# Gated delta rule in a decoder step: inverses turned by TensorE's transpose mode, decay sums made once, row operands spread by DMA

### What does this kernel compute?

```python
G = jnp.cumsum(g, axis=-1)                       # g: log decay per token, within a chunk
decay = jnp.exp(jnp.where(causal, G[..., :, None] - G[..., None, :], -jnp.inf))
kk = jnp.einsum('bhncd,bhnsd->bhncs', k, k)
m = jnp.where(strict, kk * decay * beta[..., :, None], 0.0)
a_mat = m + jnp.eye(C)                            # unit lower triangular
rhs = jnp.concatenate([v * beta[..., None], k * (beta * jnp.exp(G))[..., None]], axis=-1)
sol = lax.linalg.triangular_solve(a_mat, rhs, left_side=True, lower=True, unit_diagonal=True)
u, w = sol[..., :dv], sol[..., dv:]
qk = jnp.einsum('bhncd,bhnsd->bhncs', q, k) * decay
q_dec, k_dec = q * jnp.exp(G)[..., None], k * jnp.exp(G[..., -1:] - G)[..., None]
# per chunk: v_new = u - w S;  o = q_dec S + qk v_new;  S = S * exp(G_last) + k_dec^T v_new
```

### What was edited?

The running sums of the decay are made once for all chunks: in the middle of unit (1, 0) four matmuls multiply `gb_tok` with the triangular matrices (`gate_sums`) into free columns of bank 2, VectorE copies them out into `gcum` and `gend`, and later one matmul (`gate_rows`) turns `gcum` into rows. GpSimd's queue writes these rows and `betaT` to DRAM, and then loads, per unit and pair, one row of running sums and one of beta to all 128 partitions (`CUM`, `BETA`, `row_load`). `dn_cum`, `dn_inputs`, `sel`, `gbt`, `gsc` and `ekd` go; keys, values and queries are read straight from `QKV`. `BETA` shares its place with `VB`, and `CUM` with `TM`, so a load waits for the last reader of the pair before.

The identity products on whole chunks become `pe.transpose` (`turn`); the sample chunk keeps matmuls for it. The inverse `TM` isn't updated by a product of its own any more: after each level but the last, TensorE turns `TTR` and ScalarE evacuates it into `TM` (`dn_level_r`, `dn_evac_t`). The product with the identity in level 0 goes. The first decay of `KBG` and `QD` moves behind the start of the inversion. The fills keep their number (27 per pair), with new places r.

The semaphores of the three norms are merged into one set with running counts; `sel` in the constants is replaced by zeros of the same size. The core of the diff:

```diff
-        KST, VST, GBC, DIFF, DT, EXPG, KB, KBG, QD, MT, QKT, KDEC = range(12)
-        X, VN, TM, BT, RES, TTR, VB = VST, VST, GBC, DIFF, DIFF, DT, KB
+        BETA, X, CUM, DIFF, DT, EXPG, KB, KBG, QD, MT, QKT, KDEC = range(12)
+        VN, TM, BT, RES, TTR, VB = X, CUM, DIFF, DIFF, DT, BETA
         G_PAIR = [("c0", 2), ("c1", 1), ("p0", 2), ("p1", 2)]
-        for l in range(LEVELS):
-            G_PAIR += [(f"x{l}0", 1), (f"x{l}1", 0), (f"t{l}0", 0), (f"t{l}1", 1)]
+        G_PAIR += [("r00", 2), ("r01", 0)]
+        for l in range(1, LEVELS):
+            G_PAIR += [(f"x{l}0", 1), (f"x{l}1", 0), (f"t{l}0", 0), (f"t{l}1", 0 if l < LEVELS - 1 else 1)]
+            if l < LEVELS - 1:
+                G_PAIR += [(f"r{l}0", 1), (f"r{l}1", 0)]
...
+            pool.wait_ge(ab_v, 4)
+            pool.dma_start(row_dram[0].rearrange("t h c -> (t h) c"), cumT[:, :]).then_inc(row_out, 16)
+            pool.dma_start(row_dram[1, 0:NT].rearrange("t h c -> h t c"),
+                           betaT[:, 0:SEQ].rearrange("h (t c) -> h t c", t=NT)).then_inc(row_out, 16)
...
+            def row_load(u, kind, slot, t, w):
+                pool.dma_start(dnh(u, slot, w), row_dram[kind, t, :, 0:w].unsqueeze(0).broadcast_to([P, H, w])
+                               ).then_inc(row_in[u], 16)
+            for i in range(NPAIR + 1):
+                units, w = ((0, 1), P) if i < NPAIR else ((0,), TS)
+                for u in units:
+                    if i:
+                        pool.wait_ge(dn_x, 2 * (LEVELS - 1) * i + u - 1)
+                    row_load(u, 0, CUM, 2 * i + u, w)
+                for u in units:
+                    if i:
+                        pool.wait_ge(dn_r, 2 * i + u - 1)
+                    row_load(u, 1, BETA, 2 * i + u, w)
...
+            def dn_evac_t(u, n, w):
+                act.wait_ge(dn_tr, n)
+                act.activation(dnh(u, TM, w, w), bank(3 * u + 1, w, w), ACT.Copy).then_inc(dn_tm, 1)
...
+            def gate_sums():
+                pe.wait_ge(ab_v, 2)
+                pe.wait_ge(free_q, 5)
+                for at_col, name in ((TH, "upto"), (TH + 48, "after")):
+                    pe.matmul(PS[:, 2, at_col:at_col + H * NT].rearrange("p (t c) -> p t c", c=H), const(name),
+                              gb_tok[:, 0:NT, 0:H], start=True, stop=True)
+                    mm = pe.matmul(PS[0:TS, 2, at_col + H * NT:at_col + H * NT + H], const(name + "_s", TS)[:, 0:TS],
+                                   gb_tok[0:TS, NT, 0:H], start=True, stop=True)
+                mm.then_inc(ab_p, 1)
+                first_sums()
...
+            def turn(out, src, w):
+                if w < P:
+                    return mm4(out, src, lambda h: const("ident"))
+                for h in range(H):
+                    ins = pe.transpose(out(h), src(h), const("ident"))
+                return ins
...
             def dn_pairs(u, n, w, cols):
                 pe.wait_ge(dn_d, n)
-                kst = dnh(u, KST, w)
-                mm4(lambda h: bank(3 * u + 1, w, w)[:, h, :], lambda h: kst[:, h, :], lambda h: dnh(u, KB, w)[:, h, :])
-                mm4(lambda h: bank(3 * u + 2, w, w)[:, h, :], lambda h: kst[:, h, :], lambda h: QKV[:, h, cols])
-                mm4(lambda h: bank(3 * u, P, w)[:, h, :], lambda h: dnh(u, VST, w)[:, h, :], lambda h: const("ident"))
+                mm4(lambda h: bank(3 * u + 1, w, w)[:, h, :], lambda h: QKV[:, H + h, cols], lambda h: dnh(u, KB, w)[:, h, :])
+                mm4(lambda h: bank(3 * u + 2, w, w)[:, h, :], lambda h: QKV[:, H + h, cols], lambda h: QKV[:, h, cols]
+                    ).then_inc(dn_e, 1)
+                pe.wait_ge(dn_os, n)
+                turn(lambda h: bank(3 * u, P, w)[:, h, :], lambda h: QKV[:, 2 * H + h, cols], w)
...
-                mm4(lambda h: bank(6, P, w)[:, h, :], lambda h: kst[:, h, :], lambda h: const("ident")
-                    ).then_inc(dn_e, 1)
+                turn(lambda h: bank(6, P, w)[:, h, :], lambda h: QKV[:, H + h, cols], w).then_inc(dn_kv, 1)
...
+            def dn_level_r(u, w, ready):
+                pe.wait_ge(dn_t, ready)
...
+                    turn(lambda h: bank(3 * u + 1)[:, h, :], lambda h: dnh(u, TTR)[:, h, :], w).then_inc(dn_tr, 1)
...
-                if not last:
-                    mm4(lambda h: bank(3 * u + 1, w, w)[:, h, :], lambda h: tt[:, h, :], lambda h: x[:, h, :])
                 mm4(lambda h: bank(3 * u + 2, w, w)[:, h, :], lambda h: x[:, h, :], lambda h: tt[:, h, :]
                     ).then_inc(dn_tt, 1)
...
+            def dn_keys(u, i, w, cols):
+                dve.wait_ge(row_in[u], 32 * i + 32)
+                dve.tensor_tensor(dnh(u, KB, w), QKV[:, H:2 * H, cols], dnh(u, BETA, w), ALU.mult).then_inc(dn_d, 1)
...
             def dn_update(u, n, w, l, last, sfx):
                 dve.wait_ge(dn_tt, n)
-                if not last:
-                    dve.tensor_tensor(dnh(u, TM, w, w), dnh(u, TM, w, w), bank(3 * u + 1, w, w), ALU.subtract)
-                    dve.tensor_tensor(dnh(u, BT, w, w), dnh(u, MT, w, w), mask(l + 1, w, sfx), ALU.mult)
                 dve.tensor_tensor(dnh(u, TTR, w, w), dnh(u, TTR, w, w), bank(3 * u + 2, w, w), ALU.subtract
                                   ).then_inc(dn_t, 1)
+                if not last:
+                    dn_next_b(u, w, l + 1, sfx)
```

More of the change, by code:

```diff
@@ L113, in constants @@
     parts["seqrow"] = rows(seq.T)
-    parts["sel"] = np.repeat(lo == np.arange(H)[None], P, axis=1)
+    parts["room"] = np.zeros((P, 4 * P))
     at, where = 0, {}
@@ L520, in program @@
         G_LAST = [("c", 2), ("p", 2)]
-        for l in range(LEVELS_S):
+        G_LAST += [("r0", 2)]
+        for l in range(1, LEVELS_S):
             G_LAST += [(f"x{l}", 1), (f"t{l}", 1)]
@@ L935, in _ @@
             dn_scaled(0, NT + 1, TS)
-            for l in range(LEVELS_S):
+            g_fill(NPAIR, "r0")
+            dn_evac_t(0, NT * (LEVELS - 1) + 1, TS)
+            for l in range(1, LEVELS_S):
                 g_fill(NPAIR, f"x{l}")
-                if l:
-                    dn_evac_x(0, NT * LEVELS + l + 1, TS)
+                dn_evac_x(0, NT * (LEVELS - 1) + l, TS)
                 g_fill(NPAIR, f"t{l}")
@@ L1212, in first_sums, with gate_rows @@
                 row_sums(1, 0, None)
-            qkv_unit(1, 0, first_sums)
+            def gate_sums():
[8 more added lines that the diff above has]
+                first_sums()
+            def gate_rows():
+                pe.matmul(PS[0:H * (NT + 1), 7, 0:P], gcum[:, :, :].rearrange("p t c -> p (t c)"), const("ident"),
+                          start=True, stop=True).then_inc(ab_p, 1)
+            qkv_unit(1, 0, gate_sums)
+            pe.wait_ge(ab_v, 3)
             qkv_unit(1, 1, lambda: row_sums(1, 1, 1))
@@ L1329, in _ @@
             g_fill(NPAIR, "c")
-            dn_cum(0, NT + 1, TS, slice(SEQ, T), "_s")
             g_fill(NPAIR, "p")
             dn_pairs(0, NT + 1, TS, slice(SEQ, T))
-            for l in range(LEVELS_S):
+            g_fill(NPAIR, "r0")
+            dn_level_r(0, TS, NT * LEVELS + 1)
+            for l in range(1, LEVELS_S):
                 g_fill(NPAIR, f"x{l}")
-                dn_level_x(0, TS, NT * (LEVELS + 1) + l + 1, NT + 1 if l == 0 else None)
+                dn_level_x(0, TS, NT * (LEVELS - 1) + l)
                 g_fill(NPAIR, f"t{l}")
-                if l:
-                    dn_level_t(0, TS, NT * (LEVELS - 1) + l, l == LEVELS_S - 1)
+                dn_level_t(0, TS, NT * (LEVELS - 1) + l)
             g_fill(NPAIR, "k")
@@ L1734, in _ @@
                 for u in range(2):
-                    dn_inputs(u, P, ds(2 * P * i + P * u, P), gb_tok[:, 2 * i + u, :])
+                    dn_keys(u, i, P, ds(2 * P * i + P * u, P))
                 for u in range(2):
                     dn_diff(u, 2 * i + (u + 1), P, "")
-                for u in range(2):
-                    dn_decay(u, 2 * i + (u + 1), P, ds(2 * P * i + P * u, P))
                 for u in range(2):
@@ L1744, in _ @@
                     dn_first_t(u, P)
-                g_lows(i, "p1")
                 dve.drain()
                 for u in range(2):
-                    dn_first(u, 2 * LEVELS * i + (u + 1), P, "")
-                g_lows(i, "t01")
+                    dn_next_b(u, P, 1, "")
+                for u in range(2):
+                    dn_decay(u, 2 * i + (u + 1), P, ds(2 * P * i + P * u, P))
+                g_lows(i, "p1")
+                g_lows(i, "r01")
                 for l in range(1, LEVELS):
```

194 lines of the change are left out of this document (111 added, 83 removed).

### Where does the old version spend its time?

One profiled execution on the slowest core, in us unless ns is written; L12 is line 12 of the kernel. 1 busy time (PEld: TensorE's weight loads), 2 busy tenths in 40 slices (PEclk: granted clock), 3 DMA queues, 4 the chain that ended last, 5 costly groups with the idle time before them and its releaser, 6 DMA issues.

```text
span 3472.6 us, 56768 instructions
## 1 busy us (share of the span) xinstructions
PE 3355.6 (97%) x21442; PEld 3290.8 (95%) x21442; DVE 2590.0 (75%) x4995; ACT 1019.7 (29%) x1349; POOL 974.6 (28%) x773
## 2 busy tenths in 40 slices
PE   7999999999999999998998999999999999999996
PEld 6999999899999999998997999999999999999996
DVE  5554444233433389999997999999999999999996
ACT  5742222321423232223553222222222222222222
POOL 0000000000000111111002555555555555555550
PEclk9999999999999999999998999999999999999998
DMA  2111011111432233335889999989999999998992
GB/s 110 36 46 36 30 36 65 69 44 47 142 93 79 91 107 112 109 102 161 269 266 318 333 328 338 330 316 328 329 336 326 320 327 336 332 323 320 330 325 102
DMA packets 304353, 698.48 MB, mean 201 GB/s; under 512 B 23872, under 2 KB 124224, under 8 KB 303200
## 3 DMA queue, kind: packets, MB, share of 16 engines
q0 software_dynamic: 98592, 362.97, 28.7%
q1 hardware_dynamic: 104112, 276.89, 23.5%
q10 hardware_dynamic: 101520, 56.89, 5.4%
HBM read 604.44 MB, written 92.22 MB: 201 GB/s over the span
## 4 chain that ended last, share of the span: by engine, by line
PE 76%; DVE 17%; DMA 2%; DVEq 2%; issue 1%; ACT 1%; ACTq 0%; SPq 0%; POOL 0%; PEldq 0%; POOLq 0%
PE PS L1547 29%; PE PS L366 16%; PE PS L1530 14%; PE PS L1231 6%; PE PS L1261 5%; DVE HOTG L2068 3%; PE PS L1462 2%; DVE HOT L2064 1%; PE PS L384 1%; DVE HOT L2065 1%; DVE fold L1996 1%; DVE besti L1940 1%; DVE sc L1931 1%; DVE besti L1932 1%; DVEq L1994 1%
## 5 line engine op out<-in xcount | busy, mean ns | idle before, releaser
L1547 PE MATMUL PS<-AH,VH 128*128 128x368 f32 x2048 | 514.3, 332 | 16.2 <-DVE VL L2091 9.9
L1547 PE MATMUL PS<-AH,VL 128*128 128x368 f32 x2048 | 516.0, 333 | 0.0
L755 POOL DMA_INDIRECT SLOT<-rows_u,EID x256 | 346.0, 1352 | 594.6 <-DVE XLF L2107 266.9
L1547 PE MATMUL PS<-AL,VH 128*128 128x368 f32 x2048 | 510.2, 330 | 0.0
L755 POOL DMA_INDIRECT SLOT<-rows_v,EID x256 | 332.1, 1297 | 207.7 <-DVE SLOT L2098 169.5
L1547 PEld LDWEIGHTS PS<-AH,VH 128*128 128x128 f32 x2048 | 366.0, 189 | 18.2 <-DVE VL L2091 11.1
L1547 PEld LDWEIGHTS PS<-AL,VH 128*128 128x128 f32 x2048 | 366.6, 189 | 0.0
L1547 PEld LDWEIGHTS PS<-AH,VL 128*128 128x128 f32 x2048 | 366.3, 189 | 0.0
L2107 DVE SCALAR_TENSOR_TENSOR XLF<-SLOT,GA,XLF 128x1024 f32<-128x1024 f32 x256 | 327.6, 1280 | 1.4 <-DMA SLOT<-rows_v,EID 1.3
L1115 ACT ACTIVATE VH<-VRAW 128x512 fp32r<-128x512 f32 x256 | 157.9, 628 | 568.5 <-PE PS L1547 567.7
L2098 DVE SCALAR_TENSOR_TENSOR SLOT<-SLOT,XHF 128x1024 f32<-128x1024 f32 x256 | 311.8, 1219 | 8.1 <-DMA SLOT<-rows_u,EID 8.0
(11 more groups left out here) (333 smaller groups left out, 6453.1 us busy)
## 6 DMA issues: line engine op xcount, KB each, us to landing
RAW<-experts_u SPq DMA_DIRECT2D x128, 512.0 KB, 5.9
VRAW<-experts_v SPq DMA_DIRECT2D x256, 256.0 KB, 5.8
gate_matrices<-stg ACTq DMA_DIRECT2D x21, 2048.0 KB, 10.3
GW<-gate_matrices SPq DMA_DIRECT2D x96, 384.0 KB, 6.9
RAW<-weights SPq DMA_DIRECT2D x69, 512.0 KB, 3.5
activations<-AS SPq DMA_DIRECT2D x64, 368.0 KB, 2.5
AS<-activations SPq DMA_DIRECT2D x64, 368.0 KB, 3.0
GW<-gate_matrices SPq DMA_DIRECT2D x32, 320.0 KB, 5.8
```

What stands on the lines that cost most here:

```text
L755: pool.indirect_dma_start(out=SLOT[n % NSLOT][:, :], out_offset=None, in_=table, in_offset=bass.IndirectOffsetOnAxis(ap=ids, axis=0)).then ...
L1547: mm = pe.matmul(PS[:, 4 + 2 * (d % 2) + t, 0:CH], w[:, d % 2, c * P:c * P + P], x[:, c, t * CH:t * CH + CH], start=(c == 0 and n == 0), s ...
```

### How long did it take before?

| | |
|---|---|
| median of 3 runs | 3471.6 us (3467.39 to 3478.94) |
| span of the profiled execution | 3472.6 us |
| TensorE busy | 3355.6 us, 97% of the span |
| VectorE / ScalarE / GpSimd busy | 75% / 29% / 28% |
| delta rule stage | 209 to 683 us |
| starts of the four pairs and of the sample chunk | 218.55, 311.00, 404.77, 500.10, 595.40 us |

### What happened to the run time?

Faster: a run takes 1.6% less time than it did.

| | before | after |
|---|---|---|
| median | 3470.95 us (3467.39 to 3478.94, 4 runs) | 3414.18 us (3412.31 to 3417.2, 4 runs) |
| ratio of after to before | | 0.9836, 95% interval 0.9823 to 0.985 |
| span of the profiled execution | 3472.6 us | 3412.7 us (its time 3414.73) |
| start of the first pair, of the sample chunk, of its products with the state | 218.55, 595.40, 622.00 us | 217.47, 537.58, 559.51 us |

The account below looks back on a forecast made before the run. TensorE, busy 97%, bounds the kernel, so only work or waits off its queue count: 27.4 + 25.9 + 4.8 + 7.2 - 2.2 - 1.1 = 62.0 us, 3472.6 to 3410.6 us; range 3390 to 3442.

Parts of the forecast that it names:

- Pair start: First fill to first product of dn_pairs: 7.4 us each instead of 56.96 for four, 27.4 us saved.
- What the products then wait for: dn_pairs waits for KB alone, fed by row loads landing in 2.3 us under 13.5 us of cover: cost 0.
- Rival 6: Rows late, over 13 us from request to landing, each further microsecond costing 4; 3420 at 16 us; chance 0.02.
- Turning: 64 groups of four products become transpose-mode turns, 0.45 instead of 0.855 us each: 25.9 us saved.
- Chain of a level: New order in the inversion's levels adds no wait except a late evacuation at r3, 4 x 0.55 = 2.2 us lost.
- Rivals 2 and 3: 2: turning gains nothing, 3437, chance 0.15; 3: levels get 20 new waits of 1 us each, 3431, chance 0.05.
- rival 1: Turning is cheaper, 0.2 us per turn: 3395; chance 0.20.
- rival 5: Slower: turns do not overlap, 1.87 us per turn, 91 us lost: 3501; chance 0.04.
- Level 0: End of dn_pairs to first product of level 1: waits go or are covered, 4.8 us saved beside the turning.
- Sample chunk: First fill to the products with the stored state: 26.6 to 19.4 us, 7.2 saved, some 4 if clock stays low.
- rival 4: The clock falls with each stretch of turns, 32 x 1.5 = 48 us: 3459, no change; chance 0.04.
- Added on TensorE: Four sums and one turned row, 10 records at about 0.11 us amid two projection units: 1.1 us added.

Follow-up runs that it names:

- the second experiment: Changed kernel with two groups of four full products and two four-column products put back per unit of the four pairs, without their waits: 3426.09 us, +11.9.
- the two late kernels: Changed kernel with GpSimd requesting the beta rows of later pairs later, at two different points: 3424.26 us and 3414.14 us.
- the early rows: Changed kernel with the first pair's row loads requested earlier, second unit first, not after the whole query convolution: 3406.56 us (one run).
- The experiment: Changed kernel with every turning again a group of four products by the identity: 3440.75 us, +26.6.
- the second of the late ones: Changed kernel with beta loads requested when the pair ahead has its state updated, not when its last level is solved: 3414.14 us.
- the first of the late kernels: Changed kernel with beta loads of pairs 1 to 3 requested only when ScalarE has cleared the gate third behind the second unit: 3424.26 us, +10.1.

### Why was the prediction right or wrong?

The forecast of 3410.6 us lies 3.6 under the median, and the sign and the size of the gain came out. That the sum came out so near is in part luck: the pair starts saved 1.9 us less than their terms and the sample chunk 2.5 less, and the rest of the pairs 2.7 more. By its steps:

*Pair start.* 7.4 forecast, 7.39 to 7.40 measured in three of four, with the boundary wait that was foreseen, 0.64 in the row of 383.66, and the clock at 1.00. That TensorE's own work is over half of the saving is shown by the second experiment.

*What the products then wait for.* Right for pairs 2 to 4, where the rows were asked for early enough, as the two late kernels show; of the 13.5 us of cover, 12.2 lie between the last request and the first product (294.75 to 306.95). Wrong for the first pair: "Cost 0" was worked out from a residual of the pair ahead, and the first pair has none. There GpSimd's queue waited for the convolution's last rows and asked at 217.23 us, 0.24 ahead of the pair start; the four loads took 7.1 us in place of the 2.3 that I had taken for one, and TensorE waited 1.78 in the row of 226.74. With its effect on the second unit this is the 2.8 us that the early rows took off the first pair. I had named the queue and not asked what stands in it ahead of the first load. Rival 6 had late rows, but by over 13 us to landing and in every pair; 3.5 is the median here.

*Turning.* The saving per turn was sized as 0.855 - 0.45 = 0.405 us; it measured 0.45, with 0.395 for a turn. The mechanism, four full loads at the pace of loads, is in line with four records at 0.099, where a group of products has eight at 0.107 (0.855 / 8); the load records of turns are 141 ns long in the mean and those of the fp32 products 191. The experiment puts the turns, the wait at r3 included, at 26.3 us against 25.9 - 2.2 = 23.7. The late evacuation at r3 is real: 0.46 against 0.55 forecast. The Trainium skill ("TensorE: Matmul & The Clock Gate", Terms) has the transpose mode four times faster for FP32; here a turn is 0.84 / 0.395 = 2.1 times faster than the group of products that it replaces.

*Chain of a level.* 7.08 us against 7.2; no other new wait. Rivals 2 and 3 fall by this row, rival 1 by the 0.395, rival 5 by it too.

*Level 0.* From the end of `dn_pairs` to the first product of level 1 it takes 321.17 - 316.37 = 4.80 us against 6.96, 2.16 less. Two turns at 0.45 are 0.9 of it, and the other 1.26 a pair are 5.0 us, 4.8 forecast.

*Sample chunk.* Here the sum missed: 21.93 us against 19.4. About 1 us of it is the wait of 1.20 at 550.57 for ScalarE to clear the gate's bank, where the sum had such boundaries at two other places only; 1.5 (21.93 - 20.40) is the low clock from about 552.6 to 556. That the clock is no part of the change but differs from run to run is shown by the kernels with the same code there: 20.40 and 20.66 us at 1.00, and 24.74 with 0.50 in its last 8 us. The 26.60 of before hold a low clock too, so the 4.7 saved are not the change alone.

*The clock with the turns* (rival 4). 14 us full of turns and products were granted 1.00, and each of the four pairs as a whole too, so the rival falls. The rule of the Trainium skill behind it (same page, Part 4) is not refuted for turns alone, since no stretch here holds nothing else.

*Added on TensorE.* The four sums take 0.87 us (80.96 to 81.83) and the turned row 0.34 (189.34 to 189.68), 1.2 together and 1.1 forecast. The stage yet began 1.1 us earlier, since the projections began at 56.36 us in place of 58.95; in the other kernels with the change they begin at 56.05 to 59.22, so this is no effect of it.

*Around the stage.* That "nothing that can be measured lies around it" was loose: the profiled execution took 3414.73 us for a span of 3412.7. And the later stages, which were to keep their length, took 2.6 us more in this profile; the other profiles put that within their spread, so it says nothing of the change.

### What carries over to other kernels?

Where TensorE is full, price a change by the starts of its timeline: work taken out of the sequence counts in full only if it had hidden nothing itself. Here two blocks of 2.53 us put back cost 4.4 a pair, because they hide a wait of 0.7. How thick a cover is shows in kernels that move one request: 14.2 us ahead it cost nothing, 2.6 ahead it cost 2.00. Work out the cover for the first round of a loop by itself, because what hides a load in the steady state is often not there yet. When a wait is hidden by filler work, look at it again when the filler is moved: here one edit was worth 2.8 us alone and 6.6 by the medians on top of another.

### What was not expected of the hardware?

Whether the clock falls behind a wait of about 2 us isn't settled by the code. The first pair's start is the same in the changed kernel and in the second of the late ones; TensorE waited 1.78 and 1.83 us there. The windows behind these waits, of the one and of the other:

```profile
226.70:236.00 9.30, 7.16 (x55) 6.87 (x56) 4.67 (x12) 5.68 (x14) 0.00 (x0) 1.00 0.06 22
```
```profile
229.40:240.00 10.60, 9.55 (x62) 9.27 (x62) 4.96 (x13) 5.79 (x14) 0.00 (x0) 0.84 0.06 19
```

1.00 in the one, 0.84 in the other; the first of the late kernels, with the same code there and a wait of 2.01, had 0.83. A wait of some 2 us had better be priced as its own length plus a microsecond or more that comes in some executions: in that kernel a pair was 4.7 us longer at 0.83 with a wait of 2.00, and 3.4 at 1.00 with one of 2.34. What decides it stays open. And one line of 2 KB read to all 128 partitions landed in 3.5 us in the median, against 2.3 for the plain 256 KB transfer of the earlier trace rows, but in 7.1 us when four of them and a load of 512 KB were under way together. The kernel with early rows bears on which of the two makes it slow: its four, issued from 213.95 on and so ahead of the load at 218.00, took 4.4 us, and that load 4.5 in place of 7.1. That points to the load among them for the larger part; the load by itself was not moved.
